# The second turn's first lane copies go in front of its tokens, and adaLN parts 6 and 7 are summed at other places

## The diff under test

In turn 1 of both layers' experts ScalarE makes the lane copy of phase 0, and VectorE those of phases 0 and 1, before the tokens of turn 1 are made; the register loads of the token places stand before the wait for `xs`. ScalarE puts each pair of chunks of the gather's second half into `xs` as soon as that pair is gathered, where it waited for all eight chunks before the first. In the first layer alone, part 6 is summed by TensorE before the gather's second half, into banks 4 and 5 of PSUM, and its `ada_cols` stands within that gather; part 7's VectorE work goes from beside phases 4 and 5 of turn 1 to the place between phases 2 and 3, and its `ada_cols` from the end of turn 1 to the place between those phases.

```diff
@@ -586,9 +586,9 @@
...
             vec(4, 0, dwr[DW_ROWS:2 * DW_ROWS, :], DW_ROWS)
 
-            def ada_rows(part):
+            def ada_rows(part, bank=6):
                 act.wait_ge(ada_used, 2 * part + 2)
-                a.activation(rowsum[:, :], ps[:, 6:8, :].rearrange("p b n -> p (b n)"), ACT.Copy).then_inc(rows_ready, 1)
+                a.activation(rowsum[:, :], ps[:, bank:bank + 2, :].rearrange("p b n -> p (b n)"), ACT.Copy).then_inc(rows_ready, 1)
 
             def ada_back(part, bank=6):
@@ -688,19 +688,29 @@
...
                 act.sem_inc(m.dna, 1)
 
-                def turn(i):
-                    own = 0 if first_turn(i) else act.value_load(tab[0:1, bass.ds(i * NSUB + (1 + TAB + 4 * NB), 1)], min_val=0, max_val=PIECE)
+                def own_place(i):
+                    return act.value_load(tab[0:1, bass.ds(i * NSUB + (1 + TAB + 4 * NB), 1)], min_val=0, max_val=PIECE)
+
+                def copy_lane(i, ph, own):
+
+                    loaded(act, l, i, ph)
+                    act.nop(nofuse=True)
+                    a.activation(piece(l, i, ph, PIECE), piece(l, i, ph, own), ACT.Copy).then_inc(m.lane1, 1)
+
+                def turn(i, own=None):
+                    first = isinstance(i, int) and i == 0
+                    second = isinstance(i, int) and i == 1
+                    if not first and not second:
+                        own = own_place(i)
 
                     def repeat(ph):
-
-                        loaded(act, l, i, ph)
-                        act.nop(nofuse=True)
-                        a.activation(piece(l, i, ph, PIECE), piece(l, i, ph, own), ACT.Copy).then_inc(m.lane1, 1)
-
-                    first = isinstance(i, int) and i == 0
+                        copy_lane(i, ph, own)
+
                     for ph in range(4):
-                        if not first:
+                        if not first and not (second and ph == 0):
                             repeat(ph)
+                        if second and ph == 2 and part is not None:
+                            ada_back(part, 3)
                     act.wait_ge(m.used[1], i + 1)
                     act.wait_ge(m.hid, i + 1)
@@ -717,18 +727,21 @@
...
                     a.activation(dn[:, 0:512], ps[:, 6, :], ACT.Copy).then_inc(m.dna, 1)
                     if first:
-                        act.wait_ge(m.gath, 9)
+                        if part is not None:
+                            ada_rows(part - 1, 4)
+                        act.wait_ge(route_ready, l + 1)
+                        own = own_place(1)
+                        copy_lane(1, 0, own)
                         for b in range(4):
+                            act.wait_ge(m.gath, 6 + b)
                             sorted_tokens(1, b)
                         if part is not None:
-                            ada(part - 1)
-                    if isinstance(i, int) and i == 1 and part is not None:
-                        ada_back(part, 5)
-
-                turn(0)
-                act.wait_ge(route_ready, l + 1)
+                            ada_back(part - 1)
+                        return own
+
+                own = turn(0)
                 passes = act.value_load(tab[0:1, 0:1], min_val=MINP, max_val=MAXP)
-                turn(1)
+                turn(1, own)
                 with act.Fori(2, passes) as i:
                     turn(i)
@@ -1192,10 +1205,11 @@
...
                 passes = dve.value_load(tab[0:1, 0:1], min_val=MINP, max_val=MAXP)
 
-                def expert_tokens(i):
-
-                    at = [dve.value_load(tab[0:1, bass.ds(i * NSUB + (j + TAB + 2 * NB), 1)], min_val=0, max_val=NPOS * DC)
-                          for j in range(NSUB)]
+                def token_places(i):
+                    return [dve.value_load(tab[0:1, bass.ds(i * NSUB + (j + TAB + 2 * NB), 1)], min_val=0, max_val=NPOS * DC)
+                            for j in range(NSUB)]
+
+                def expert_tokens(i, at):
                     for j in range(NSUB):
                         v.scalar_tensor_tensor(out=xg[:, SLOTS * j:SLOTS * (j + 1), :],
@@ -1244,24 +1258,34 @@
...
                 n0 = route_ins.n
 
-                def turn(i):
+                def own_places(i):
+                    return [dve.value_load(tab[0:1, bass.ds(i * NSUB + (j + TAB + 4 * NB), 1)], min_val=0, max_val=j * PIECE)
+                            for j in (2, 3)]
+
+                def copy_lanes(i, ph, own):
+
+                    loaded(dve, l, i, ph)
+                    dve.nop(nofuse=True)
+                    v.tensor_copy(piece(l, i, ph, 2 * PIECE), piece(l, i, ph, own[0])).then_inc(m.lane23, 1)
+                    dve.wait_ge(m.lane23, ((i - 1) * PHASES + ph) * 2 + 1)
+                    dve.nop(nofuse=True)
+                    v.tensor_copy(piece(l, i, ph, 3 * PIECE), piece(l, i, ph, own[1])).then_inc(m.lane23, 1)
+
+                def turn(i, own=None):
                     lk = Link(dve, m.link, i * EXPERT_LINKS + n0)
                     first = first_turn(i)
-                    own = [0 if first else dve.value_load(tab[0:1, bass.ds(i * NSUB + (j + TAB + 4 * NB), 1)], min_val=0, max_val=j * PIECE)
-                           for j in (2, 3)]
+                    second = isinstance(i, int) and i == 1
+                    if not first and not second:
+                        own = own_places(i)
 
                     def repeat(ph):
-
-                        loaded(dve, l, i, ph)
-                        dve.nop(nofuse=True)
-                        v.tensor_copy(piece(l, i, ph, 2 * PIECE), piece(l, i, ph, own[0])).then_inc(m.lane23, 1)
-                        dve.wait_ge(m.lane23, ((i - 1) * PHASES + ph) * 2 + 1)
-                        dve.nop(nofuse=True)
-                        v.tensor_copy(piece(l, i, ph, 3 * PIECE), piece(l, i, ph, own[1])).then_inc(m.lane23, 1)
+                        copy_lanes(i, ph, own)
 
                     if not first:
-                        for ph in range(4):
+                        for ph in range(2 if second else 0, 4):
                             repeat(ph)
+                            if second and ph == 2 and part is not None:
+                                ada_rows(part)
                     dve.wait_ge(m.sig, i + 1)
                     lk(v.tensor_tensor(hid, ps[:, 4, :], sigb, ALU.mult))
@@ -1269,32 +1293,31 @@
...
                         dve.wait_ge(m.used[5], 1)
                         v.tensor_copy(dn[:, 512:1024], ps[:, 7, :]).then_inc(m.dnd, 1)
+                        own = own_places(1)
+                        copy_lanes(1, 0, own)
+                        copy_lanes(1, 1, own)
                         dve.wait_ge(m.tables_mm, 2)
                         link(v.tensor_copy(slotof[:, :, :], ps[:, 5, 0:2 * MAXP].rearrange("p (i n) -> p i n", i=2)))
...
                         v.tensor_scalar(scat[:, :], iota[:], slotof[:, 0, 0:1], slotof[:, 1, 0:1],
                                         ALU.is_equal, ALU.mult).then_inc(m.sc, 1)
+                        at = token_places(1)
                         dve.wait_ge(m.xs, 8)
                         if part is not None:
                             dve.wait_ge(cols_mm, part)
-                        expert_tokens(1)
+                        expert_tokens(1, at)
                     else:
-                        early = isinstance(i, int) and part is not None
                         repeat(4)
-                        if early:
-                            ada_rows(part, (0,))
                         repeat(5)
-                        if early:
-                            ada_rows(part, (1,))
-                        expert_tokens(i + 1)
+                        expert_tokens(i + 1, token_places(i + 1))
                         dve.wait_ge(m.used[5], i + 1)
                         v.tensor_scalar(scat[:, :], iota[:], slotof[:, 0, bass.ds(i, 1)], slotof[:, 1, bass.ds(i, 1)],
...
                         v.tensor_copy(dn[:, 512:1024], ps[:, 7, :]).then_inc(m.dnd, 1)
                     assert lk.n == EXPERT_LINKS, lk.n
-
-                turn(0)
-                turn(1)
+                    return own
+
+                turn(1, turn(0))
                 with dve.Fori(2, passes) as i:
                     turn(i)
@@ -1397,7 +1420,7 @@
...
 
             params(0, 0)
-            def ada_sum(part):
+            def ada_sum(part, bank=6):
 
                 if part == 0:
@@ -1411,7 +1434,7 @@
...
                         for j in range(4):
                             w = ada_alt[part][:, 4 * h + j, :] if part in ADA_ALT else adabuf[:, h, j, :]
-                            last = mm(ps[32 * j:32 * j + 32, 6 + n, :], cb32[:, 4 * h + j, :],
+                            last = mm(ps[32 * j:32 * j + 32, bank + n, :], cb32[:, 4 * h + j, :],
                                       w[:, n * 512:(n + 1) * 512], start=(h == 0), stop=(h == 1), **kw)
                     last.then_inc(ada_used, 1)
@@ -1599,6 +1622,9 @@
...
```

(19 more changed lines are left out.)

## What the kernel has to compute

```python
for i in range(DEPTH):                                   # DEPTH = 2
    mod = c_act @ ada_w[i] + ada_b[i]                    # 6 parts of 1024 a layer
    sh1, sc1, g1, sh2, sc2, g2 = jnp.split(mod, 6, axis=-1)
    h = modulate(rmsnorm(x, norm1_g[i]), sh1, sc1)
    m = conformer_conv(h, ...) if i % 2 == 0 else rglru_block(h, ...)
    x = x + g1[:, None, :] * m
    h = modulate(rmsnorm(x, norm2_g[i]), sh2, sc2)
    x = x + g2[:, None, :] * hier_moe(h, ...)
fsh, fsc = jnp.split(c_act @ fin_ada_w + fin_ada_b, 2, axis=-1)
return modulate(rmsnorm(x, fin_g), fsh, fsc)

# hier_moe: 256 tokens, top-1 of 4 groups, top-2 of its 8 experts, 32 experts
# for every block of rows with its expert e:
hid = jax.nn.silu(xb @ w_gate[e]) * (xb @ w_up[e])       # 1024 -> 512
y = hid @ w_down[e]                                      # 512 -> 1024
```

## Baseline

| | before |
|---|---|
| median of 3 runs (lowest to highest) | 1315.34 us (1312.56 to 1318.64) |
| the profiled execution's own time | 1314.14 us |
| its span | 1312.2 us |
| TensorE busy with matmuls | 998.0 us, 76% of the span |
| VectorE busy | 602.6 us, 46% |
| ScalarE busy | 363.8 us, 28% |
| DMA moved | 473.11 MB, mean 361 GB/s |
| chain that ended last, by engine | PE 39%; DMA 36%; DVE 15%; SPq 4%; issue 3%; ACT 2% |

### One profiled run, no edit

One profiled execution on the slowest core, in us unless ns is written; L12 is line 12 of the kernel. 1 busy time (PEld: TensorE's weight loads), 2 busy tenths in 40 slices (PEclk: granted clock), 3 DMA queues, 4 the chain that ended last, 5 costly groups with the idle time before them and its releaser, 6 DMA issues.

```text
span 1312.2 us, 17789 instructions
## 1 busy us (share of the span) xinstructions
PE 998.0 (76%) x6388; PEld 545.8 (42%) x6388; DVE 602.6 (46%) x1027; ACT 363.8 (28%) x406; POOL 59.0 (4%) x85
## 2 busy tenths in 40 slices
PE   6999899856756766776769978986676666757767
PEld 4786776413312312331327867843222212213325
DVE  2684747137334424353442697563253343234334
ACT  2203332213222312232223251323132222223232
POOL 0000200000000000000000640020000000000000
PEclk8899989877878968878899998898887788888979
DMA  9939956997899999989999987666989999999991
GB/s 350 313 157 380 358 212 268 421 417 315 356 422 374 372 423 421 415 335 403 420 418 398 409 324 300 262 276 272 421 338 420 423 422 421 423 420 423 422 421 77
DMA packets 88436, 473.11 MB, mean 361 GB/s; under 512 B 11560, under 2 KB 22344, under 8 KB 41544
## 3 DMA queue, kind: packets, MB, share of 16 engines
q1 hardware_dynamic: 87800, 472.29, 89.0%
q10 hardware_dynamic: 592, 0.23, 0.1%
HBM read 565.82 MB, written 1.05 MB: 432 GB/s over the span
## 4 chain that ended last, share of the span: by engine, by line
PE 39%; DMA 36%; DVE 15%; SPq 4%; issue 3%; ACT 2%; DVEq 1%; ACTq 0%
DMA wbuf<-in_moe_w_down 16%; DMA wbuf<-in_moe_w_up 15%; PE ps L1625 10%; PE ps L1661 8%; PE ps L1451 4%; DVE wbuf L1257 3%; DVE wbuf L1260 3%; PE ps L1464 2%; DMA adabuf<-in_ada_w 2%; PE ps L1471 2%; SPq L430 2%; PE ps L1605 2%; SPq L468 2%; DMA wbuf<-in_ada_w 1%; DVE side L851 1%
## 5 line engine op out<-in xcount | busy, mean ns | idle before, releaser
L1625 PE MATMUL ps<-wbuf,rowsum 128*32 128x512 f32 x2368 | 349.3, 750 | 220.6 <-DVE wbuf L1260 218.0
L698 ACT ACTIVATE wbuf<-wbuf 128x2048 f32 x102 | 194.5, 1911 | 467.1 <-DMA wbuf<-in_moe_w_up 230.0
L1625 PEld LDWEIGHTS ps<-wbuf,rowsum 128*32 128x32 f32 x2368 | 96.0, 151 | 469.7 <-DVE wbuf L1260 223.8
L1257 DVE COPY wbuf<-wbuf 128x2048 f32 x102 | 125.0, 1226 | 330.2 <-DMA wbuf<-in_moe_w_up 189.7
L1661 PE MATMUL ps<-wbuf,V 128*32 128x512 f32 x1184 | 152.1, 663 | 42.6 <-DVE wbuf L1260 41.9
L1260 DVE COPY wbuf<-wbuf 128x2048 f32 x102 | 125.2, 1227 | 15.0 <-DVE wbuf L1257 9.8
L1661 PEld LDWEIGHTS ps<-wbuf,V 128*32 128x32 f32 x1184 | 38.6, 120 | 145.8 <-issue 91.1
L1605 PE MATMUL ps<-sg,V 128*128 128x256 f32 x304 | 73.5, 386 | 2.7 <-DVE V L1293 2.7
L1605 PEld LDWEIGHTS ps<-sg,V 128*128 128x128 f32 x304 | 55.3, 191 | 24.9 <-issue 14.5
L1451 PE MATMUL ps<-side,wbuf 128*128 128x256 f32 x256 | 57.6, 390 | 0.8 <-ACT side L618 0.8
L1451 PEld LDWEIGHTS ps<-side,wbuf 128*128 128x128 f32 x256 | 50.2, 197 | 8.0 <-issue 1.0
(11 more groups left out here) (341 smaller groups left out, 984.5 us busy)
## 6 DMA issues: line engine op xcount, KB each, us to landing
wbuf<-in_moe_w_gate SPq DMA_DIRECT2D x152, 1024.0 KB
wbuf<-in_moe_w_down SPq DMA_DIRECT2D x148, 1024.0 KB
wbuf<-in_moe_w_up SPq DMA_DIRECT2D x144, 1024.0 KB
adabuf<-in_ada_w SPq DMA_DIRECT2D x18, 2048.0 KB, 13.5
wbuf<-in_ada_w SPq DMA_DIRECT2D x3, 4096.0 KB, 19.2
wbuf<-in_cm_w SPq DMA_DIRECT2D x8, 1024.0 KB, 12.5
side<-in_moe_w_up SPq DMA_DIRECT2D x8, 1024.0 KB, 11.2
adabuf<-in_fin_ada_w SPq DMA_DIRECT2D x4, 2048.0 KB, 9.9
```

The source lines that it names most:

```text
L698: a.activation(piece(l, i, ph, PIECE), piece(l, i, ph, own), ACT.Copy).then_inc(m.lane1, 1)
L1257: v.tensor_copy(piece(l, i, ph, 2 * PIECE), piece(l, i, ph, own[0])).then_inc(m.lane23, 1)
L1625: last = mm(ps[SLOTS * j:SLOTS * (j + 1), bank, :], xg[:, SLOTS * j:SLOTS * (j + 1), 4 * h + k], piece(l, i, ph, j * PIECE)[:, k * F:(k + ...
```

## On the chip

Change in run time: -0.63%.

The changed kernel takes 1307.06 us (median of 8 runs, 1304.61 to 1308.63), the kernel before in the same comparison 1314.85 us (median of 8, 1312.56 to 1318.64). The ratio is 0.9937, 95% interval 0.9923 to 0.9951: about 8 us faster. The profiled executions have spans of 1305.8 us and 1312.2 us.

A forecast was written before the change was run, and what follows sets the result against it. The prediction took the weights' DMA to bound the kernel, losing time only in two holes; 4.9 us (second layer) + 3.1 us (first layer) = 8.0 us, so 1315.3 - 8.0 gives 1307.3 us, 1302 to 1313 in 8 of 10 cases.

The forecast's parts named there:

- the two places that pay: Start of turn 1 in the second layer, 4.9 us, and turn 2 of the first layer, 3.1 us.
- What bounds the kernel, and that only the holes count: Where the change acts: the weights' DMA engines are full, and time is lost only where no ring buffer is free.
- Part 6's new place brings nothing: First layer, turn 1's start: DMA engines are full throughout, so summing part 6 earlier gains nothing.
- Part 7 on VectorE, ahead of turn 2's tokens, holds turn 2 by 3.1 us, and costs nothing in its new place: First layer: without part 7's 5.24 us, turn 2 starts 3.1 us earlier; moved, it lies under the wait for phase 3.
- The second layer gives 4.9 us: 2.2 by the tokens, nearly 2.9 by the lane copies: Second layer, turn 1's start: tokens 2.2 us earlier, 2.9 us of lane copies nearly whole, all of it DMA standstill.
- the strongest way to the other side: Both layers' turn 1 starts later as phase 1's weights land late and part 7 delays phase 3's copies: 1319 us.
- ScalarE's four token copies held the tokens, and running them under the gather frees them: Second layer, turn 1: copies wait for the whole gather; with three of four under it, tokens start 2.2 us earlier.
- No later wait takes the gain back, as the loops behind run at the full rate: Behind the holes, both layers' loops run at the full DMA rate, so the 8.0 us stay.

## Afterwards

### Why the prediction was right

The prediction was 1307.3 us (1302 to 1313) and 0.62 for faster by over 0.5%; measured were 1307.06 us and a ratio of 0.9937 (0.9923 to 0.9951). The time and the two places that pay were right; of the account behind it, one step missed, one term was mis-sized and one hole was left out.

How near the number came is in part luck. The sum started from a median of 3 runs of the kernel before, 1315.34 us; in later sessions its medians were 1312.98 (22 runs) and 1312.91 (17 runs). The profiled executions of the two kernels differ by 6.5 us (1314.14 and 1307.66), and a kernel with the token copies alone put back, whose two stretches are within 0.5 us of the changed kernel's, was 6.5 us faster than the kernel before in its own session (1306.48 and 1312.98). So the gain is 6.5 to 8 us, and the medians don't tell 7 from 8.

The main cause: the change shortens two stretches in which the DMA engines, which run full at some 420 GB/s ahead of them and behind them, stand still because a buffer comes free too late. In the second layer the stretch from the slot tables' matmuls to turn 1's first matmul falls from 11.22 to 6.85 us, and the next loads, those of the down weights, follow the tables after 16.35 instead of 20.37 us: 4.0 us. In the first layer the loads of turn 2's down weights follow those of its gate weights after 33.22 instead of 36.53 us: 3.3 us. Together 7.3 us, beside 7.8 us between the medians and 6.5 us between the profiled executions. With adaLN part 7 alone put back, the first layer's stretch was 36.53 us again and the kernel took 1310.69 us; with the second layer's start alone put back (lane copies, token copies and register loads), its stretch was 11.22 us again and the kernel took 1310.26 us. Both kernels kept their other stretch (6.77 and 33.58 us), and against the kernel before in their own sessions they were 2.3 and 2.7 us faster.

- *What bounds the kernel, and that only the holes count.* Right, for these two places. Where the DMA engines were full, in the first layer's turn 1, TensorE started the turn 1.5 us earlier (264.86 instead of 266.32 us), and phase 3's weights still landed at the same time (copies at 286.80 before, 287.06 after). But there were more than two holes. At the start of turn 2 of the second layer the DMA share in windows of 5 us was 0.82, 0.89 and 0.24 from 955 to 970 us before, and is 0.73, 0.51 and 0.66 from 950 to 965 us after: in both kernels the down loads follow the up loads after 13.37 us, and that hole is left as it was.
- *Part 6's new place brings nothing.* Right as far as the traces go: with part 6 alone put back, neither stretch grew by more than 0.5 us, and its profiled execution took 1307.89 us beside 1307.66. The median of its runs was 1308.86 us, ratio 0.9961 (0.9948 to 0.9974), so the medians alone leave room for a few us, which stays open.
- *Part 7 on VectorE, ahead of turn 2's tokens, holds turn 2 by 3.1 us, and costs nothing in its new place.* Right: 3.3 us, and VectorE still waited 4.68 us for weights behind its rows.
- *The second layer gives 4.9 us: 2.2 by the tokens, nearly 2.9 by the lane copies.* Mis-sized, 4.4 us to the first matmul and 4.0 us to the next loads. The lane copies left the path as forecast (2.90 us between tokens and matmuls became 0.06), but the tokens came only 1.5 us earlier. VectorE now waits for phase 1's weights in front of the slot tables, whose copy starts 2.08 us after their matmuls began instead of 1.01 us. This is a small dose of what the prediction named as the strongest way to the other side, weights of phase 1 that land late. The last 0.35 us went behind it: from turn 1's first matmul to the down loads' issue it was 9.15 us before and 9.50 after, with a granted clock of 0.78 and 0.75 there.
- *ScalarE's four token copies held the tokens, and running them under the gather frees them.* This step missed. With these copies alone behind the whole gather again, the stretch was 7.08 us instead of 6.85. The tokens need two things, the token copies and 2.2 us of register loads, and the kernel before made them in series. In the changed kernel neither the copies nor the wait for them holds the tokens, but VectorE's own order: phase 1's weights, two lane copies, the slot tables, the register loads. With the token copies and the register loads both at their old places, and the lane copies in front, the stretch grew to 8.45 us. The prediction left out that the change also moves the register loads in front of the wait. By the trace either move alone would do, as the last token copy ends at 897.2 us and the register loads begin behind 898.8; the one with the register loads alone put back was not run.
- *No later wait takes the gain back, as the loops behind run at the full rate.* Nearly right in the sum, but not in the way it was put. Right behind the second stretch the changed kernel led by 7.6 us (down loads at 912.28 instead of 919.92), at the end by 6.5 us (spans of 1305.8 and 1312.2); where that 1.2 us went stays open. Between the two stretches the lead of the changed kernel went from 3.7 us (loads issued at 564.45 instead of 568.13) to 6.2 us and back to 3.3 us at the start of the second layer's turn 1 loads. TensorE's granted clock made the rise, and 1.7 us of the fall; the last section has the rows. The rest of the fall stays open.

The parts don't add. In the second layer the stretch to turn 1's first matmul was 8.45 us with the lane copies alone in front, so these gave 11.22 - 8.45 = 2.77 us; it was 8.63 us with the token copies and register loads alone at their new places, which gave 2.59 us. All together gave 4.37 us, 0.99 us less than the sum of 5.36, which is about the 1.07 us by which the slot tables come later. To the next loads, where the hole ends, the two gave 3.11 and 2.92 us (17.26 and 17.45 us instead of 20.37) and all together 4.0 us: there the loss by joining them is 2.0 us. Neither part is the main one.

### What to carry to other kernels

In a kernel that is bound by its loads, look for the windows in which the DMA share falls to zero, and follow from the load that ends each back to the wait that released its buffer: only work on that way is worth moving. Work moved in front of another must have its data by then; here the copies of a phase that landed late gave back 1 us of 5.4 to the first matmul. When two waits end at nearly the same place, undo the parts one by one and together: one alone can look worthless (0.2 us here for the token copies) though the pair is worth 1.6 us.

### What the runs showed that was not expected

**A register load from a table costs about 0.6 us on VectorE's queue.** A turn needs four for its tokens. The chain of waits of the changed kernel in the second layer shows them one by one (start, duration, what; DVEq is VectorE's queue):

```profile
899.08 0.30 DVEq L1209
...
899.41 0.19 DVEq L1209
...
899.69 0.31 DVEq L1209
```

Each place is two pieces, 0.30 and 0.19 us, a third of 0.02 us and small gaps, 0.6 us from one to the next (899.08 to 899.69). In the changed kernel these loads were on the way to turn 1's first matmul, longer than the token arithmetic (1.67 us) that they serve.

**TensorE's granted clock moves the loads of a load-bound kernel too.** One phase of 32 matmuls in the first layer's loop, same work, before (timeline, then windows) and after (the same):

```profile
578.35 6.31 PE L1625 MATMUL ps<-wbuf,rowsum 128*32 128x512 f32 x32 [3.43 <-DVE wbuf L1260]
```

```profile
578.00:580.00 2.00, 1.65 (x8) 0.41 (x12) 0.89 (x2) 0.12 (x1) 0.00 (x0) 0.50 1.03 434
```

```profile
574.84 3.67 PE L1651 MATMUL ps<-wbuf,rowsum 128*32 128x512 f32 x32 [3.59 <-DVE wbuf L1272]
```

```profile
574.00:576.00 2.00, 1.16 (x12) 0.53 (x16) 1.38 (x2) 0.61 (x2) 0.00 (x0) 1.00 1.02 430
```

After nearly the same idle time, 3.43 and 3.59 us, the granted clock was 0.50 (1.2 GHz) in one run and 1.00 (2.4 GHz) in the other, and the phase took 6.31 or 3.67 us. The next gate loads went out at 585.05 and 578.89, so the lead grew by 2.5 us. Later it went the other way: ahead of the second layer's experts the chain has 32 matmuls of the logits with 3.98 us before and 4.88 us after (granted clock 1.00 and 0.78), and 64 of the projection before it with 15.70 and 16.48 us (0.89 and 0.85). The Trainium skill, page "TensorE: Matmul & The Clock Gate", section "Part 1: The HAM clock gate", puts the rule behind this as "the default state is throttled, and activity releases the throttle"; the phase after idle time at 0.50 agrees with it, and the one at 1.00 shows that such a gap does not always bring the clock down. The runs of one kernel spread widely: the changed kernel with its lane copies put back had ten runs from 1303.9 to 1313.9 us, the fastest four at a mean granted clock of 0.873 to 0.877 and the slowest two at 0.864 and 0.865. But with part 7 put back ten runs from 1309.0 to 1313.8 us show no such order (0.866 at the fastest, 0.868 at the slowest), so the clock as the cause of the spread is not shown. The spread is wider than the whole effect of the change, which is why stretches within a layer, which repeat to 0.1 us (6.77 to 6.85) and 0.5 us (33.22 to 33.70) over kernels that should agree, tell its parts apart better than the medians do.
